# Expert weights laid out by unit, and the prompt's gate and up product in one group per expert

**Profile.** The page is one execution under the profiler, slowest core; times in us unless marked ns, Lnnn a source line. Parts: engine busy times, 40 slices in busy tenths (PEclk is TensorE's granted clock), DMA queues, the critical chain, the costliest instruction groups (busy, mean ns, idle before and its releaser), DMA issues. The chain is left out here.

```text
span 1621.5 us, 21520 instructions
## 1 busy us (share of the span) xinstructions
PE 1447.0 (89%) x7320; PEld 1016.2 (63%) x7320; DVE 932.7 (58%) x1324; ACT 721.8 (45%) x1157; POOL 182.2 (11%) x255
## 2 busy tenths in 40 slices
PE   5999997599999969869998969999999999948997
PEld 4777775365565535458887746666666666627885
DVE  5444443377677748723347856677676676643553
ACT  4333433376666747722221544444444444423332
POOL 1111111000000000010000111112112121021110
PEclk9999998699999979989998979999999999978999
DMA  8533322713111054064432756878878788753331
GB/s 257 94 111 110 110 97 85 252 64 114 70 63 55 20 190 156 29 208 156 140 123 87 262 169 220 263 252 270 256 261 267 254 262 265 245 164 126 126 135 65
DMA packets 118847, 261.53 MB, mean 161 GB/s; under 512 B 7648, under 2 KB 37472, under 8 KB 115720
## 3 DMA queue, kind: packets, MB, share of 16 engines
q1 hardware_dynamic: 110592, 233.55, 41.2%
q0 software_dynamic: 7168, 25.17, 6.7%
q10 hardware_dynamic: 1032, 2.10, 1.1%
HBM read 194.20 MB, written 66.58 MB: 161 GB/s over the span
## 5 line engine op out<-in xcount | busy, mean ns | idle before, releaser
L1742 DVE TENSOR_TENSOR moe_w_lo<-ring,moe_w_hi 128x2048 fp32r<-128x2048 f32 x96 | 220.3, 2296 | 163.5 <-ACT moe_w_hi L1681 163.4
L1681 ACT ACTIVATE moe_w_hi<-ring 128x2048 fp32r<-128x2048 f32 x96 | 183.7, 1914 | 204.0 <-PE moe_p_g L1864 82.2
L1413 PE MATMUL mix_p_big<-kept_out_w,mix_m_hi 128*128 128x512 f32 x384 | 126.4, 411 | 4.6 <-DVE mix_m_lo L1288 2.4
L510 PE MATMUL proj_p_out<-proj_w_hi,proj_h_hi 128*128 128x512 f32 x264 | 110.8, 420 | 9.5 <-DVE proj_q_hl L408 9.5
L1872 PE MATMUL moe_p_gu<-ring,moe_xT_r 128*64 128x512 f32 x512 | 116.9, 598 | 0.0
L510 PE MATMUL proj_p_out<-proj_w_lo,proj_h_hi 128*128 128x512 f32 x264 | 105.0, 398 | 0.0
L510 PE MATMUL proj_p_out<-proj_w_hi,proj_h_lo 128*128 128x512 f32 x264 | 104.9, 397 | 0.0
L962 DVE TENSOR_REDUCE sample_ntop<-sample_p_s 128x1 f32<-128x1024 f32 x64 | 78.2, 1222 | 37.4 <-PE sample_p_s L784 36.7
L798 PEld LDWEIGHTS sample_p_t<-sample_ident_r,sample_probs_r 128*128 128x128 f32 x688 | 73.1, 142 | 23.2 <-ACT sample_probs L900 6.6
L1413 PEld LDWEIGHTS mix_p_big<-kept_out_w,mix_m_hi 128*128 128x128 f32 x384 | 73.1, 196 | 21.4 <-issue 2.6
L798 PE MATMUL sample_p_t<-sample_ident_r,sample_probs_r 128*128 128x128 f32 x688 | 80.1, 246 | 5.0 <-ACT sample_probs L900 2.5
(11 more groups left out here) (298 smaller groups left out, 3122.4 us busy)
## 6 DMA issues: line engine op xcount, KB each, us to landing
ring<-in_w_gate SPq DMA_DIRECT2D x32, 1024.0 KB, 5.6
ring<-in_w_up SPq DMA_DIRECT2D x32, 1024.0 KB, 7.6
ring<-in_w_down SPq DMA_DIRECT2D x32, 1024.0 KB, 7.2
qT_d<-proj_qT SPq DMA_DIRECT2D x12, 1024.0 KB, 3.9
sample_q<-qT_d SPq DMA_DIRECT2D x8, 1024.0 KB, 5.3
proj_x<-in_x SPq DMA_DIRECT2D x12, 512.0 KB, 4.3
proj_w_raw<-in_w_in SPq DMA_DIRECT2D x8, 768.0 KB, 5.6
kT_d<-proj_kT SPq DMA_DIRECT2D x12, 512.0 KB, 3.6
```

Source lines behind the costliest of these rows:

```text
L510: last = pe.matmul(p_out[:, cols], h[:, s, k, :], w[:, k, cols], start=(k == 0 and n == 0), stop=(k == KC - 1 and n == 2))
L1413: mm = pe.matmul(p_out[:, cols], m[:, s, k, :], ww[:, k, cols], start=(k == 0 and n == 0), stop=(k == KC - 1 and n == 2))
L1681: act.activation(w_hi[:, at % SPLIT], raw[:, at % RAW], ACT.Copy).then_inc(hi_made, 1)
L1742: dve.tensor_tensor(w_lo[:, at % SPLIT], raw[:, at % RAW], w_hi[:, at % SPLIT].bitcast(F32), ALU.subtract).then_inc(lo_made, 1)
```

**Timings so far.**

- time, median of 3 runs: 1625.5 us (1622.51 to 1626.88)
- the profiled execution's own time: 1623.36 us
- its span: 1621.5 us
- PE busy: 1447.0 us (89%)
- DVE busy: 932.7 us (58%)
- ACT busy: 721.8 us (45%)
- read from HBM, written: 194.20 MB, 66.58 MB
- mean granted clock of TensorE: 0.947

**Computes.**

```python
D_MODEL, N_EXPERTS, D_EXPERT, CAPACITY_FACTOR = 1024, 16, 512, 2
cap = CAPACITY_FACTOR * N // N_EXPERTS            # N = 1024 or 512 tokens
logits = jnp.einsum('nd,de->ne', hf, w_router, preferred_element_type=jnp.float32)
aff = jax.nn.softmax(logits, axis=-1)
gates, idx = lax.top_k(aff.T, cap)
xe = hf[idx]
a = jnp.einsum('ecd,edf->ecf', xe, w_gate)        # all float32
u = jnp.einsum('ecd,edf->ecf', xe, w_up)
ye = jnp.einsum('ecf,efd->ecd', jax.nn.silu(a) * u, w_down)
ye = gates[..., None].astype(ye.dtype) * ye
out = jnp.zeros_like(hf).at[idx].add(ye)
```

**Patch.** The host lays each unit of `w_gate`, `w_up` and `w_down` out as 128 rows of 2048 elements, so that a partition's part of a load is one run of 8 KB instead of four of 2 KB; slots and sizes are the same. On TensorE both prompt groups of gate and up are issued after the sample's product of the second half, one behind the other; each counts `pair_done` at its end as before.

```diff
@@ expert_unit
-    w = w[row] if isinstance(row, int) else w[bass.ds(row, 1)].rearrange("a r c -> (a r) c")
-    w = w.rearrange("(k p) c -> p k c", p=P)
-    return w[:, j // 2 * FC:(j // 2 + 1) * FC, :] if j < 4 else w[:, :, (j - 4) * BANK:(j - 3) * BANK]
+    part = j // 2 if j < 4 else j - 4
+    w = w[row, part] if isinstance(row, int) else w[bass.ds(row, 1), part].rearrange("a p n -> (a p) n")
+    return w.rearrange("p (k c) -> p k c", c=BANK)
@@ gate_up
-                if half == 0 and later(e, 1):
-                    pe.wait_ge(mul_made, e * 2)
-                prompt(p_gu, at - 1, xT_r, half * FC, half == 0, half == 1)
+                if half == 1:
+                    if later(e, 1):
+                        pe.wait_ge(mul_made, e * 2)
+                    prompt(p_gu, at - 3, xT_r, 0, True, False)
+                    prompt(p_gu, at - 1, xT_r, FC, False, True)
@@ kernel
+    for name in ("w_gate", "w_up"):
+        w = arrays[name].reshape(EXPERTS, 2, FC, P, D_EXPERT)
+        arrays[name] = np.ascontiguousarray(w.transpose(0, 1, 3, 2, 4)).reshape(EXPERTS, 2, P, UNIT)
+    w = arrays["w_down"].reshape(EXPERTS, FC, P, 2, BANK)
+    arrays["w_down"] = np.ascontiguousarray(w.transpose(0, 3, 2, 1, 4)).reshape(EXPERTS, 2, P, UNIT)
```

**Forecast.** TensorE, busy throughout the 40.00 us shown, was taken as the bound. Waits of 22 us, less 3 us for switches and 4 us for the layout, gave plus 15 us: 1640 us, range 1621 to 1655.

**After the run.** The kernel now needs 1.1% more time.

The changed kernel takes 1643.0 us (median of 4 runs, 1639.4 to 1647.3), the kernel before 1625.0 us on the same chip: a ratio of 1.0111, 95% interval 1.0087 to 1.0135. It is slower by 18 us, or 1.1%.

The account below looks back on a forecast made before the run.

Parts of the forecast that it names:

- TensorE is the bound, and at best the switches are saved, 3 us.: Expert stage: same 32 prompt matmuls; at best two sample/prompt switches go, some 0.2 us per expert, about 3 us in all.
- The gate load goes out 5.6 us later, and the wait is 1.6 us, or 1.3 with the new layout.: Next expert's first gate load issues at 1200.8, not 1195.22; TensorE waits 1.6 us before the transposes; layout takes off 0.3.
- The 5.6 us taken for the landing: Median landing of a gate load in the kernel before, putting the weights there at 1206.4 for ScalarE's split.
- Over 14 experts 22 us, plus 19 with the switches.: Expert stage: the 1.6 us wait over 14 experts is 22 us, less 3 us for the switches: plus 19 us.
- The new layout takes 0.3 us off the landing, 4 us in all.: Weight loads: 8 KB rows shorten the landing and so the wait by 0.3 us, 4 us in all, giving plus 15 us.
- The load lands within 4 us and the wait vanishes.: Strongest opposing case: longer rows and an empty queue remove TensorE's wait; about 1622 us; within 0.3% was given 0.20.

**Why the prediction was right, and where its terms were off.**

The changed kernel took 1643.0 us where 1640 was forecast, for the reason that was given, but by terms of which two were much too small and opposite in sign.

The main cause of the 18 us: with both prompt groups behind the sample's second half, the ring slots of the next expert's first gate and up units come free some 5.8 us later against the work that follows (the gate load goes out 9.5 us before TensorE is ready for the transposes of the next expert's prompt rows, instead of 15.3). The split of that gate unit stands in the in-order queues of ScalarE and VectorE ahead of the low part of the next expert's inputs. The transposes write the bank that this low part is read from, so TensorE waits for it, 6.46 us instead of 2.48 in the first expert and 1.07 to 1.34 us in each of 14 further ones, where the kernel before has no wait. Put only that split behind the inputs in the changed kernel, with the loads as late as ever, and the wait is gone: 1615.4 us. Hold only those loads in the kernel before, with no matmul moved, and the wait is back, 1.47 to 1.78 us: 1662.7 us, near the 1664.2 us of the regrouping in the old layout.

Point by point:

- "TensorE is the bound, and at best the switches are saved, 3 us." Right in kind. With the wait gone, by the split put behind the inputs, one expert takes 29.68 us instead of 30.11, which over 14 of them is 6 us, twice the forecast.
- "The gate load goes out 5.6 us later, and the wait is 1.6 us, or 1.3 with the new layout." Right in the mechanism and near in size: the regrouping alone gave 1.79 to 2.03 us, 1.90 in the mean, with the layout 1.07 to 1.34. The 0.3 us that were lacking are two small terms: TensorE is ready 9.5 us after the issue and not 9.7, as the 32 prompt matmuls in one group take 7.09 us and two groups of 16 take 3.65 us each, and the transposes start 0.2 us after the first half of the low part is through. The 5.6 us taken for the landing was good by luck. It is a median over two kinds of gate load, which in the kernel before landed in 7.3 us (the one in question) and 5.3 us (the other) in the expert looked at; issued later, the one in question landed in 5.5 us.
- "Over 14 experts 22 us, plus 19 with the switches." This is the term that was mis-sized. The regrouping alone costs 39 us. The sum had no term for TensorE's clock: after waits of 1.8 to 1.9 us the granted clock fell to 0.50 in 7 of 13 experts, and the 16 matmuls behind took 5.35 us instead of 3.65, some 12 us in all. Nor had it a term for the first two experts, which cost 8.9 us there, the first of them with a wait of 7.26 us (1.6 us of it is in the sum, as the second expert's wait). The longer waits, 1.9 us instead of 1.6, are 4 us over 14, and the larger saving by the switches takes 3 us off again.
- "The new layout takes 0.3 us off the landing, 4 us in all." The other mis-sized term. By itself it changes nothing (1624.1 us, ratio 0.9993), but together with the regrouping it took off 21 us, from 1664.2 to 1643.0. The gate load reached its split 4.87 us after issue instead of 5.58, medians over 14 experts. The waits, 1.9 us without the layout and 1.2 with it, are shorter by the same 0.7 us and not by 0.3, 10 us over 14 of them. And behind the shorter waits the clock stayed up: of the 14 stretches of 3 us behind them 13 have a granted clock of 1.00 and the last has 0.72, so that 6 of the 7 falls are gone, another 10 us.
- The two errors, 20 us too little loss and 17 us too little relief, cancelled. The closeness of the sum is luck to that extent.
- "The load lands within 4 us and the wait vanishes." It didn't happen; with the layout the load reached its split in 4.8 to 5.0 us.

What stays open: what decides whether the clock falls behind a wait, and with it how much of the 21 us is fixed. With the regrouping alone it fell behind waits of 1.80 to 1.91 us and stayed up behind the two longest, 1.99 and 2.03 us; in the changed kernel it fell once, behind 1.27 us. The changed kernel's four runs spread from 1639.4 to 1647.3 us, and their mean granted clocks go the same way, 0.946 for the fastest, then 0.945, 0.944 and 0.943. That fits a few more falls in the slower ones, which isn't shown, as only the fastest has a trace.

**What to carry to other kernels.**

When work is regrouped on a saturated engine, ask first which release moves with it, and then follow the in-order queues: the price was set by an instruction that needed nothing from the late load and only stood behind one that did. Here, with the ready work put ahead of the work that waits for the load, the load's lateness cost nothing; look next for the load's own deadline. A change that is worth nothing on a full engine (here the layout, 1624.1 against 1624.8 us) can be worth much once another change has made that engine wait (here 21 us).

**What was not expected of the hardware.**

A wait of under 2 us on TensorE cost nearly twice its length. With the regrouping alone, in the old layout, the granted clock was at the 1.2 GHz level behind some waits of 1.80 to 2.03 us and at full level behind others (5.35 us in 7 of 13 experts, 3.65 in the rest, for the same 16 matmuls), with TensorE busy for 29 us and more ahead of each. The longest wait, 2.03 us, is one of those behind which it stayed up:

```profile
1174.69 0.81 PE L1840 MATMUL moe_p_t<-moe_ident_r,ring_r 64*128 64x64 f32 x8 [2.03 <-DVE moe_xT_lo L1748]
1175.44 3.65 PE L1872 MATMUL moe_p_yr<-ring,moe_hT_r 128*64 128x512 f32 x16
```

After the 6.46 us wait of the changed kernel's first expert it stood low for 8 us (columns: us, busy time of PE, PE's weight loads, DVE, ACT and POOL, then the granted clock, the DMA share and GB/s):

```profile
972.00:976.00 4.00, 3.18 (x18) 2.83 (x19) 2.67 (x5) 0.60 (x1) 1.64 (x2) 0.50 0.48 177
976.00:980.00 4.00, 4.00 (x11) 3.13 (x10) 0.15 (x1) 0.00 (x0) 0.21 (x1) 0.50 0.55 185
980.00:984.00 4.00, 4.00 (x17) 3.23 (x17) 1.21 (x1) 2.32 (x2) 0.00 (x0) 0.92 0.00 0
```

In the kernel before, where that wait is 2.48 us, the first two of these stretches have 0.62 and 0.95.
